# Moving sixteen weight subtractions from VectorE to Pool in a hybrid encoder step

**Profile.** One profiled execution on the slowest core, in us unless ns is written; L12 is line 12 of the kernel. 1 busy time (PEld: TensorE's weight loads), 2 busy tenths in 40 slices (PEclk: granted clock), 3 DMA queues, 4 the chain that ended last, 5 costly groups with the idle time before them and its releaser, 6 DMA issues. The chain is left out here.

```text
span 221.8 us, 3998 instructions; the slowest of 8 cores (216.4 to 221.8 us)
## 1 busy us (share of the span) xinstructions
PE 209.3 (94%) x1428; PEld 182.3 (82%) x1428; DVE 157.1 (71%) x397; ACT 118.6 (53%) x267; POOL 29.1 (13%) x50
## 2 busy tenths in 40 slices
PE   8989999999999989999999899979999969799995
PEld 8979898999999686996955639958996656599994
DVE  0277954548749954989948899787879999957211
ACT  1797544736975436519858104569685964522000
POOL 3000030100410851002500004300000005000000
PEclk9999999999999999999999999997999997979999
DMA  4997389999999699996862100051620465067311
GB/s 100 277 314 208 113 178 314 325 222 294 320 329 298 180 217 266 332 284 213 263 189 59 47 0 3 0 153 64 185 78 0 112 164 175 0 165 115 102 49 49
DMA packets 18883, 37.48 MB, mean 169 GB/s; under 512 B 2992, under 2 KB 8752, under 8 KB 18736
## 3 DMA queue, kind: packets, MB, share of 16 engines
q1 hardware_dynamic: 18864, 37.23, 58.5%
HBM read 35.75 MB, written 1.47 MB: 168 GB/s over the span
## 5 line engine op out<-in xcount | busy, mean ns | idle before, releaser
L1066 DVE SCALAR_TENSOR_TENSOR wl<-wraw,const,wh 128x512 fp32r<-128x512 f32 (+2 forms) x40 | 26.2, 697 | 14.0 <-ACT wh L677 14.0
L1685 PE MATMUL J<-xh,wh 128*128 128x264 f32 (+1 forms) x112 | 33.8, 302 | 0.5 <-DVE asb L1331 0.5
L677 ACT ACTIVATE wh<-wraw,const 128x512 fp32r<-128x512 f32 (+2 forms) x40 | 25.4, 672 | 14.5 <-PE S L1795 4.5
L1685 PE MATMUL J<-xh,wl 128*128 128x264 f32 (+1 forms) x112 | 32.6, 291 | 0.0
L1685 PE MATMUL J<-xl,wh 128*128 128x264 f32 (+1 forms) x112 | 32.6, 291 | 0.0
L1731 PE MATMUL J<-wk,xp 128*128 128x144 f32 x224 | 28.8, 286 | 0.0
L1183 DVE SCALAR_TENSOR_TENSOR acc<-u,cwh,acc 128x294 f32<-128x294 f32 x60 | 27.4, 520 | 1.7 <-ACT acc L755 1.7
L1731 PEld LDWEIGHTS J<-wk,xp 128*128 128x128 f32 x224 | 28.0, 190 | 0.1
L1774 PE MATMUL S<-xr,kt 128*128 128x512 f32 x56 | 25.0, 592 | 0.0
L599 POOL TENSOR_TENSOR rinv<-msq,mhalf 128x1 f32<-128x1 f32 x14 | 16.2, 1156 | 67.1 <-ACT junk L686 67.1
L1685 PEld LDWEIGHTS J<-xh,wh 128*128 128x128 f32 x112 | 21.5, 192 | 1.7 <-DVE asb L1331 0.8
(11 more groups left out here) (288 smaller groups left out, 479.1 us busy)
## 6 DMA issues: line engine op xcount, KB each, us to landing
xp<-earlier SPq DMA_DIRECT2D x14, 512.0 KB, 11.1
xr<-earlier_rows SPq DMA_DIRECT2D x14, 512.0 KB, 7.4
wraw<-w_out SPq DMA_DIRECT2D x16, 256.0 KB, 3.9
first_raw<-w_conv SPq DMA_DIRECT2D x8, 256.0 KB, 8.5
wraw<-w_q SPq DMA_DIRECT2D x8, 256.0 KB, 8.2
wraw<-w_ag SPq DMA_DIRECT2D x8, 256.0 KB, 8.4
wraw<-w_gates SPq DMA_DIRECT2D x8, 256.0 KB, 3.6
xo<-window SPq DMA_DIRECT2D x8, 243.0 KB, 8.7
```

The costliest lines, as they stand in the source:

```text
L677: act.activation(weights(g, k, 0, WIDTHS[g])[0], raw, ACT.Copy, scale=scale).then_inc(w_hi, 1)
L1066: dve.scalar_tensor_tensor(lo, src, gain[:, k:k + 1], f(hi), ALU.mult, ALU.subtract).then_inc(w_lo, 1)
L1685: last = pe.matmul(bank[0:n, 0:xb - xa], w, x[:, k, xa:xb], start=(k == 0 and m == 0), stop=(k == KT - 1 and m == 2))
```

**Old kernel.**

| | before |
|---|---|
| median of 3 runs | 224.53 us (222.65 to 224.53) |
| the profiled execution, its own time | 223.8 us |
| its span, slowest core (core 5) | 221.8 us |
| spans of the eight cores | 216.4 to 221.8 us |
| TensorE busy, core 5 | 209.3 us (94%) |
| VectorE busy | 157.1 us (71%) |
| ScalarE busy | 118.6 us (53%) |
| Pool busy | 29.1 us (13%) |
| VectorE low halves of groups 6 and 7 (L1068) | 16 instructions, 10.5 us |

**Computes.**

```python
h = rmsnorm(x, norm_g)
proj = h @ w_in                       # 1024 x 2832
...                                   # attention (512), gated linear attention (256), convolution (256)
y = jnp.concatenate([y_attn, y_gla, y_conv], axis=-1) @ w_out      # 1024 x 1024
return x + y, new_k, new_v, s_fin, new_conv
```

**Modification.** The 16 subtractions of groups 6 and 7 leave VectorE's list and are done by Pool: eight after its zeros and before the three powers `o_rms`, eight after them. They count on a semaphore of their own, `out_lo`, which SyncE waits for before it reloads a raw buffer of these groups, and TensorE before the output products. ScalarE's list and the order of all else are unchanged. Lines that only leave VectorE's list are cut to a few.

```diff
+        out_lo = sem("output_weights_lo")
...
                     n = g * KT + k
-                    if n >= KT + W_RAW:
+                    if n >= IN_GROUPS * KT + W_RAW:
+                        sp.wait_ge(out_lo, n - W_RAW + 1 - IN_GROUPS * KT)
+                    elif n >= KT + W_RAW:
                         sp.wait_ge(w_lo, n - W_RAW + 1)
...
+            def split_weights(g, ks):
+                for k in ks:
+                    hi, lo = weights(g, k, 0, WIDTHS[g])
+                    src, _, _ = raw_weights(g, k)
+                    pool.wait_ge(w_hi, g * KT + k + 1)
+                    pool.tensor_tensor(lo, src, f(hi), ALU.subtract).then_inc(out_lo, 1)
...
             zero(6)
+            split_weights(6, range(0, 8))
             o_rms(0)
             o_rms(1)
             o_rms(2)
+            split_weights(7, range(0, 8))
...
                     dve.wait_ge(w_hi, n + 1)
-                    if g < IN_GROUPS:
-                        dve.scalar_tensor_tensor(lo, src, gain[:, k:k + 1], f(hi), ALU.mult, ALU.subtract).then_inc(w_lo, 1)
-                    else:
-                        dve.tensor_tensor(lo, src, f(hi), ALU.subtract).then_inc(w_lo, 1)
+                    dve.scalar_tensor_tensor(lo, src, gain[:, k:k + 1], f(hi), ALU.mult, ALU.subtract).then_inc(w_lo, 1)
...
             gate_scale(4)
-            split_weights(6, range(0, 1))
             softmax_norm(0)
...
             softmax_max(3)
-            split_weights(6, range(3, 4))
             gate_scale(7)
-            split_weights(6, range(4, 6))
             conv_silu()
...
             add_residual(0)
-            split_weights(7, range(6, 7))
             add_residual(1)
-            split_weights(7, range(7, 8))
             add_residual(2)
...
-                    pe.wait_ge(w_lo, (group_of(use) + 1) * KT)
+                    pe.wait_ge(out_lo, (group_of(use) + 1 - IN_GROUPS) * KT)
```

More of the change, by code:

```diff
@@ L1590, in _ @@
             gate_silu(1)
-            split_weights(6, range(1, 2))
             mask_scores(1)
@@ L1597, in _ @@
             gate_silu(5)
-            split_weights(6, range(2, 3))
             mask_scores(2)
@@ L1609, in _ @@
             y_attention(1)
-            split_weights(6, range(6, 8))
             take_pT(2)
@@ L1632, in _ @@
             take_pT(4)
-            split_weights(7, range(0, 2))
             y_attention(3)
             conv_end()
-            split_weights(7, range(2, 4))
             y_attention(4)
@@ L1641, in _ @@
             split_y(6)
-            split_weights(7, range(4, 6))
             add_residual(0)
-            split_weights(7, range(6, 7))
             add_residual(1)
-            split_weights(7, range(7, 8))
             add_residual(2)
```

**Estimate beforehand.** The prediction took VectorE, nearly full from 165 to 193 us, as the bound before TensorE fills to the end. It summed 224.5 - 2.5 (relief) + 2.8 (collisions) to about 224.8 us, range 221.3 to 227.5 us.

**After the run.** Run time went up by 4.8%.

The kernel became slower: 236.24 us (median of 4 runs, 232.61 to 237.95) against 223.59 us (4 runs, 222.32 to 224.53). Two of the four changed executions ran slower than the others with some cores at a lower clock, and the ratio, 1.048 with a 95% interval of 1.031 to 1.066, is taken without them. The profiled execution took 232.61 us, its slowest core, core 0, 230.8 us from first to last instruction.

A forecast was written before the change was run, and what follows sets the result against it.

The forecast's parts named there:

- TensorE is full from 193 us on: From 193 us to the end TensorE is busy 7.00 of 7.00 us, so the change must pay between 165 and 193 us.
- VectorE's relief: Between 165 and 193 us, VectorE's gain of 4.2 us, capped by TensorE's idle 4.1 us, was counted as 2.5 us.
- A Pool subtraction takes 1.1 us: On Pool, each moved subtraction was estimated at twice a memset of 512 columns (532 ns), 1.1 us.
- A VectorE instruction with two SBUF operands can wait for a running Pool subtraction: Assumed for VectorE's critical stretch, where the second group follows the powers at 187 us; no profile row showed it.
- Five such collisions of half a length: VectorE instructions with two SBUF inputs wait five times, half an estimated Pool subtraction each, costing 2.8 us.
- If every subtraction blocks VectorE in full: Rival: every Pool subtraction blocks VectorE for its full length, giving 227 us or more; slower by over 1% had chance 0.30.

**Why the prediction was wrong.**

The prediction was 224.8 us, no change, with a range up to 227.5 us; the kernel took 236.24 us against 223.59 us (ratio 1.048). **The main cause is that VectorE instructions which read two SBUF tensors wait while Pool subtracts: VectorE's remaining instructions grew by 14.3 us, nearly all of it in eight places, of which five, with 10.9 us, lay on the chain that ended last. Of the 10.5 us of subtractions that VectorE gave away, only 2.4 us had lain on the old kernel's chain.** With 16 subtractions of constants merely added on Pool, and waited for by nobody, the old kernel went from 224.63 to 237.74 us and VectorE's unchanged work grew by 14.1 us; with Pool as busy as in the change but writing instead of reading, the slowdown was 0.4% in place of 4.8%.

- *TensorE is full from 193 us on, so VectorE's work there is off the path and only what comes before counts.* The row covered 193 to 200 us, and even in the old kernel a full TensorE did not mean that VectorE had time to spare. TensorE's last product before its second round of output products ended at 201.12 us, and the next one waited for VectorE's low half of y (`yl`), done at 201.16 us, behind the state updates (`stp`, `stq`). In the changed kernel the four `stq` updates took 3.96 us for 1.15, and TensorE idled 2.8 us ahead of the same products. They then took 6.20 for 4.67 us, at a granted clock of 0.79 from 207 to 215 us.
- *VectorE's relief is worth 2.5 us.* The sign was right; the size stays open between 1.3 and 2.4 us. With Pool writing only, and its second run moved behind the critical stretch, the kernel was 0.6% faster (interval 0.2 to 1.0%), about 1.3 us; in its profiled execution the end came 2.4 us earlier than before, counted from the second chunk's scores, a point that both chains pass, and 2.4 us of the subtractions had stood on the old chain.
- *A Pool subtraction takes 1.1 us.* It took 1.25 to 1.54 us, 1.32 on average. The changed kernel's powers and low halves came later, but that lateness is not what costs: with the same busy time in memsets the kernel took 225.65 us.
- *A VectorE instruction with two SBUF operands can wait for a running Pool subtraction.* Right as a mechanism. The Trainium skill, SBUF — State Buffer, Who interferes with whom, says that such an instruction contends with a GpSimd one that reads SBUF and not with one that only writes it. The traces agree: a multiplication of 128x528 (`th`) took 1.44 us beside subtractions, 0.70 us beside memsets.
- *Five such collisions of half a length cost 2.8 us.* This is the step that failed. There were eight stretched places, not five, and they grew by 13.5 us, not 2.8. Three things were wrong in it. A hold can last for several Pool instructions: a softmax sum of one column (`rden`, 64x1) was in flight for 4.18 us instead of 0.14, to the end of three subtractions. Chains of short instructions meet Pool's run again and again: three of the four `stq` updates, 0.28 us each, lasted about 1.2 us. And there was no term for TensorE's clock. Its busy time for the same 1428 products rose from 206.1 to 210.6 us on average over the eight cores, so by estimate up to 4.4 us of the loss are a lower clock that came with the holds; with memsets in place of subtractions it was 208.0 us.
- *If every subtraction blocks VectorE in full, it is 227 us or more.* This rival came nearest, and its bound was far too low. Sixteen subtractions of 1.32 us are 21 us, of which 14.3 us, two thirds, reached VectorE as longer instructions. Even the predicted 1.1 us gives 17.6 us, so the sum could have been made beforehand.

With the first group alone on Pool the kernel took 228.42 us against 224.63 us (1.4%), so the second group, right behind the three powers, carried some 3.4% of the 4.8%, with an uncertainty of about 2%. Delaying the second group behind the critical stretch gave 232.70 us against 224.63 us: the 4.18 us hold went, but the same run then held the state updates `stp` and `stq` for 4.17 and 3.16 us. How the loss divides between longer VectorE instructions and TensorE's lower clock was not separated.

**What to carry to other kernels.**

Before moving elementwise work from VectorE to an idle Pool, list the VectorE instructions that will run meanwhile and read two SBUF tensors: each may wait out a Pool instruction, and many short ones in a row wait again and again. An idle engine is not a free one; compare what the moved work gives back on the path, here 1.3 to 2.4 us of its 10.5, with Pool's whole time at it, here 21 us, as the price if all of it lands on VectorE. A full TensorE is no proof that VectorE has slack: follow the chain. A cheap test is to leave the old kernel as it is and add the work on the other engine with nobody waiting for it.

**What the runs showed of the hardware.**

- Pool waits for VectorE too, not only the other way: the subtraction that began at 166.07 us, beside a running VectorE multiplication of two SBUF operands that ended at about 166.4 us, took 1.54 us, where others took 1.25.
- Memsets on Pool left the long instructions with two SBUF operands alone (`th` 0.70 us, four `stp` updates 1.15 us), but they did hold a VectorE multiplication by a scalar, SBUF to SBUF, of 64x192: 3.32 us for 0.31, to the end of the fifth of six memsets, and 0.31 us again when the memsets came later. A smaller one of 128x4 took 0.64 us for 0.17, to the end of one memset at 175.00 us; a subtraction of two SBUF operands issued behind it ended with it (0.56 us for 0.15). The Trainium skill, SBUF — State Buffer, Who interferes with whom, says that `tensor_scalar` can enter a 2-port mode that contends with GpSimd; the traces agree.
- Not every Pool instruction that reads SBUF held one of VectorE's with two SBUF operands: in the kernel before, the softmax sum `rden` took 0.14 us at 186.64 us, while Pool's power of 8x4 ran until 187.18 us.
- How long a hold lasts varied. `stq` and `stp` got in between two neighbouring Pool instructions, with holds of about 1.2 us each; `rden` (4.18 us) got in only after three subtractions in a row, the multiplication by a scalar (3.32 us) only after five memsets. For `rden` it was the same on all eight cores (4.18 to 4.20 us). Both had been issued while Pool's last power still ran, 0.4 and 0.2 us before the first record of the run that held them; those that got in at the next boundary were issued once the run had begun. Why these two were passed over stays open.
